# Moving the block transposes of a mixture-of-experts loop from VectorE to TensorE

## The diff under test

Both transposes of a block go to TensorE, as multiplications with the identity into PSUM: two of 128x128 for the token block (`h_block`, issued right behind gate and up of the block before) and one for `gact` (`turn_product`, issued behind down). VectorE copies the first result from PSUM to `hTb`, ScalarE the second to `aT`. On TensorE the wait of gate and up for `gact_ready` and that of down for `y_ready` go away, as the new order implies them. A transpose of 128x128 puts other rows on each partition, so the weights are read in another order: a partition's part of a piece is two runs of 4 KB where it was one of 8 KB; pieces, bytes and slots stay.

```diff
-        hTb = scratch("hTb", [P, KC, BT])
+        hTb = scratch("hTb", [P, KQ, NQ, BT])
-        aT = scratch("aT", [P, KF, BT])
+        aT = scratch("aT", [P, NQ, BT])
...
-            wg_v = w_gate[0].rearrange("(g e) (q h c) f -> e g h q (c f)", g=NG, h=2, q=P)
-            wu_v = w_up[0].rearrange("(g e) (q h c) f -> e g h q (c f)", g=NG, h=2, q=P)
-            wd_v = w_down[0].rearrange("(g e) (q h c) d -> e g h q (c d)", g=NG, h=2, q=P)
+            wg_v = w_gate[0].rearrange("(g e) (h j q c) f -> e g h q j (c f)", g=NG, h=2, j=2, q=P)
+            wu_v = w_up[0].rearrange("(g e) (h j q c) f -> e g h q j (c f)", g=NG, h=2, j=2, q=P)
+            wd_v = w_down[0].rearrange("(g e) (h j q) d -> e g h q j d", g=NG, h=2, q=P)
...
+            def act_at(n):
+                act.wait_ge(at_done, n + 1)
+                nc.scalar.activation(aT[:, :, :].rearrange("q j m -> q (j m)"), bank(2)[:, 0:P], CP).then_inc(at_ready, 1)
...
                     act_silu(n)
                     act_y(n, b, i)
+                    act_at(n)
                     store_y(n, b)
...
             def h_block(n):
-
-                dve.wait_ge(hc_ready, n)
-                V.transpose(hTb[:, :, :], hcur[:, :].rearrange("q (i k) -> q k i", k=KC)).then_inc(hbt_ready, 1)
...
+                dve.wait_ge(hbt_done, n)
+                V.tensor_copy(hTb[:, :, :, :].rearrange("q c j m -> q (c j m)"), bank(1)[:, 0:DQ]).then_inc(hbt_ready, 1)
+
+            h_block(1)
+            with dve.Fori(0, dve_blocks) as n:
                 dve.wait_ge(silu_ready, n + 1)
                 V.tensor_tensor(gact[:, :], sg[:, :], bank(0)[:, FQ:2 * FQ], MUL).then_inc(gact_ready, 1)
-
-            def turn_product(n):
-
-                dve.wait_ge(gact_ready, n + 1)
-                V.transpose(aT[:, :, :], gact[:, :].rearrange("q (i k) -> q k i", k=KF)).then_inc(at_ready, 1)
...
+            def h_block(n):
+
+                pe.wait_ge(hc_ready, n)
+                for c in range(KQ):
+                    ins = T.transpose(bank(1)[:, c * P:(c + 1) * P], hcur[:, :].rearrange("t (q c) -> t c q", c=KQ)[:, c, :], ident[:, :])
+                ins.then_inc(hbt_done, 1)
+
             def gate_up(n, s, r):
...
-                    if k == 0 and not isinstance(n, int):
-                        pe.wait_ge(gact_ready, n)
                     for j in range(NQ):
                         ins = T.matmul(ps[j * BT:(j + 1) * BT, 0, 0:2 * FQ].rearrange("q (a n) -> q a n", a=2),
-                                       hTb[:, k, :],
+                                       hTb[:, k % KQ, k // KQ, :],
                                        gu_w[s][:, :, k, j * FQ:(j + 1) * FQ],
                                        start=(k == 0), stop=(k == KC - 1))
                 ins.then_inc(gu_done, 1)
+                h_block(n + 2)
+
+            def turn_product(n):
+                pe.wait_ge(gact_ready, n + 1)
+                ins = T.transpose(bank(2)[:, 0:P], gact[:, :], ident[:, :])
+                ins.then_inc(at_done, 1)
...
                 gate_up(lo, s, r)
                 if s_before is not None:
                     down(lo, s_before, r_before)
+                turn_product(lo)
...
                         gate_up(n, s, r)
                         down(n, s, r)
+                        turn_product(n)
```

More of the change, by code:

```diff
@@ L337, in build_block @@
         hc_ready = sem("hc_ready")
+        hbt_done = sem("hbt_done")
         hbt_ready = sem("hbt_ready")
@@ L341, in build_block @@
         gact_ready = sem("gact_ready")
+        at_done = sem("at_done")
         at_ready = sem("at_ready")
@@ L470, in piece @@
                 if m < 4:
-                    dst = gu_w[s][:, m % 2, m // 2 * KH:(m // 2 + 1) * KH, :].rearrange("q c f -> q (c f)")
-                    src = (wg_v, wu_v)[m % 2][bass.ds(e, 1), g, m // 2, :, :]
-                else:
-                    dst = wd_w[s][:, (m - 4) * KF // 2:(m - 3) * KF // 2, :].rearrange("q c d -> q (c d)")
-                    src = wd_v[bass.ds(e, 1), g, m - 4, :, :]
-                sp.dma_start(dst, src.rearrange("a q n -> (a q) n")).then_inc(part_in[s][m], 16)
+                    dst = gu_w[s][:, m % 2, m // 2 * KH:(m // 2 + 1) * KH, :].rearrange("q (j c) f -> q j (c f)", j=2)
+                    src = (wg_v, wu_v)[m % 2][bass.ds(e, 1), g, m // 2, :, :, :]
+                else:
+                    dst = wd_w[s][:, (m - 4) * KF // 2:(m - 3) * KF // 2, :]
+                    src = wd_v[bass.ds(e, 1), g, m - 4, :, :, :]
+                sp.dma_start(dst, src.rearrange("a q j n -> (a q) j n")).then_inc(part_in[s][m], 16)
             sp.wait_ge(conv_out, HEADS)
@@ L512, in _ @@
             sp.wait_ge(tab_ready, 1)
-            sp.wait_ge(hbt_ready, 1)
+            sp.wait_ge(hbt_done, 1)
             for s in (RING_SLOTS - 1, RING_SLOTS):
@@ L744, in block_in @@
                 if not first:
-                    pool.wait_ge(hbt_ready, n)
+                    pool.wait_ge(hbt_done, n)
                 index(n + 2, b)
@@ L951, in store_y @@
             def store_y(n, b):
-                act.wait_ge(y_ready, n + 1)
+                act.wait_ge(y_ready, n)
                 for j in range(NQ):
@@ L957, in _ @@
             act.wait_ge(y_spare, 16)
-            nc.scalar.activation(yb[0][:, 0:1], epsv[:, :], CP).then_inc(y_ready, 1)
             act_silu(0)
+            act_at(0)
             for n in range(1, 3):
@@ L1289, in h_block @@
             def h_block(n):
-                dve.wait_ge(hc_ready, n)
-                V.transpose(hTb[:, :, :], hcur[:, :].rearrange("q (i k) -> q k i", k=KC)).then_inc(hbt_ready, 1)
-            def product(n):
+                dve.wait_ge(hbt_done, n)
+                V.tensor_copy(hTb[:, :, :, :].rearrange("q c j m -> q (c j m)"), bank(1)[:, 0:DQ]).then_inc(hbt_ready, 1)
+            h_block(1)
+            with dve.Fori(0, dve_blocks) as n:
                 dve.wait_ge(silu_ready, n + 1)
                 V.tensor_tensor(gact[:, :], sg[:, :], bank(0)[:, FQ:2 * FQ], MUL).then_inc(gact_ready, 1)
-            def turn_product(n):
-                dve.wait_ge(gact_ready, n + 1)
-                V.transpose(aT[:, :, :], gact[:, :].rearrange("q (i k) -> q k i", k=KF)).then_inc(at_ready, 1)
[L1303 to L1309, removed]
                 h_block(n + 2)
[L1311 to L1314, removed]
             for k in range(KP + KC):
@@ L1613, in gate_up @@
                 ins.then_inc(gu_done, 1)
+                h_block(n + 2)
[3 more added lines that the diff above has]
+                ins.then_inc(at_done, 1)
             def down(n, s, r):
                 pe.wait_ge(at_ready, n)
-                pe.wait_ge(y_ready, n)
                 for k in range(KF):
@@ L1627, in expert @@
             def expert(v, s, r, s_before=None, r_before=None):
-                lo = 0 if s_before is None else pe.value_load(bnd[0:1, bass.ds(v, 1)], min_val=1, max_val=MAXB)
+                lo = 0 if s_before is None else pe.value_load(bnd[0:1, bass.ds(v, 1)], min_val=0, max_val=MAXB)
                 hi = pe.value_load(bnd[0:1, bass.ds(v + 1, 1)], min_val=1, max_val=MAXB)
+                if s_before is None:
+                    h_block(1)
                 gate_up(lo, s, r)
@@ L1645, in _ @@
                 pe_blocks = expert(v, v % SLOTS, v // SLOTS, (v - 1) % SLOTS, (v - 1) // SLOTS)
-            pe.wait_ge(gact_ready, pe_blocks)
             keep_warm(1, 5).then_inc(gu_done, 1)
             down(pe_blocks, (NE - 1) % SLOTS, (NE - 1) // SLOTS)
+            keep_warm(1, 5).then_inc(at_done, 1)
+            pe.wait_ge(silu_ready, pe_blocks + 1)
             keep_warm(1, 5).then_inc(gu_done, 1)
             keep_warm(1, 5).then_inc(down_done, 1)
+            pe.wait_ge(at_ready, pe_blocks + 1)
+            keep_warm(1, 5).then_inc(at_done, 1)
             keep_warm(24, 5)
```

## The computation

```python
def block_ffn(args):
    xblk, e = args
    return (jax.nn.silu(xblk @ w_gate[e]) * (xblk @ w_up[e])) @ w_down[e]

# tokens are sorted by expert, each expert's rows are padded to whole blocks
yb = lax.map(block_ffn, (xb, block_expert)).reshape(P, D)
y = jax.ops.segment_sum(yb * buf_w[:, None].astype(yb.dtype), buf_tok, num_segments=T + 1)
```

## The kernel as it stood

| what | value |
|---|---|
| median of 3 runs | 1042.19 us (1042.03 to 1042.72) |
| the profiled execution | 1042.72 us, span 1040.8 us |
| mean granted TensorE clock | 0.948 |
| TensorE busy (PE) | 920.5 us, 88% |
| VectorE / ScalarE / GpSimd busy | 479.2 / 256.4 / 320.0 us |
| queue q1 (weights and other loads) | 246.43 MB, 59.3% of 16 engines |
| gate and up matmuls (L1609) | 5056 records, 314.4 us busy, 64.6 us idle before |
| down matmuls (L1623) | 2528 records, 158.3 us busy |
| VectorE transposes L1292, L1301 | 657 ns and 423 ns each |

### Profiler output for the unedited kernel

How to read it: one execution, slowest core, us unless ns; L and a number is a source line. 1 busy time by engine, 2 the same in 40 slices (tenths; PEclk the granted TensorE clock), 3 DMA queues, 4 the chain that set the end, 5 groups by cost and what they waited for, 6 DMA issues and landing times.

```text
span 1040.8 us, 24819 instructions
## 1 busy us (share of the span) xinstructions
PE 920.5 (88%) x9634; PEld 650.4 (62%) x9634; DVE 479.2 (46%) x782; ACT 256.4 (25%) x401; POOL 320.0 (31%) x374
## 2 busy tenths in 40 slices
PE   5999999799998887989979888699896899599996
PEld 4887777378886455656747555456654565387774
DVE  4299999965544511211212111112121124799864
ACT  4246354531111000111101111011110013265652
POOL 3096594800000131222212222122221124333531
PEclk9999999899998898999999989989998899799998
DMA  8211500653029599999999999999999997823111
GB/s 241 81 41 42 182 1 7 234 215 131 39 103 396 219 380 413 419 413 408 417 417 404 399 418 413 408 416 418 411 413 407 399 356 248 304 71 132 66 55 46
DMA packets 72251, 275.37 MB, mean 265 GB/s; under 512 B 11500, under 2 KB 35112, under 8 KB 47536
## 3 DMA queue, kind: packets, MB, share of 16 engines
q1 hardware_dynamic: 50192, 246.43, 59.3%
q0 software_dynamic: 6624, 17.29, 5.0%
q10 hardware_dynamic: 15360, 10.51, 3.1%
HBM read 257.66 MB, written 23.07 MB: 270 GB/s over the span
## 4 chain that ended last, share of the span: by engine, by line
DMA 46%; PE 29%; DVE 17%; issue 4%; ACT 1%; POOL 1%; SPq 0%; POOLq 0%; ACTq 0%; DVEq 0%
DMA gu_w<-in_w_gate_dram 21%; DMA gu_w<-in_w_up_dram 12%; DMA wd_w<-in_w_down_dram 10%; PE ps L378 7%; PE ps L380 7%; PE ps L379 7%; DVE ps L1100 6%; PE ps L1609 3%; DMA wcs<-in_w_in_dram 2%; DMA xh<-h_dram 1%; DVE xh L1370 1%; PE ps L1552 1%; PE ps L1623 1%; DVE yt L1372 1%; DVE diag L1069 1%
## 5 line engine op out<-in xcount | busy, mean ns | idle before, releaser
L1609 PE MATMUL ps<-gu_w,hTb 128*32 128x256 f32 x5056 | 314.4, 398 | 64.6 <-DMA gu_w<-in_w_up_dram 32.2
L1609 PEld LDWEIGHTS ps<-gu_w,hTb 128*32 128x32 f32 x5056 | 192.8, 114 | 173.4 <-issue 95.8
L1292 DVE STREAM_TRANSPOSE hTb<-hcur 128x256 f32<-128x256 f32 x80 | 52.5, 657 | 343.9 <-PE ps L1609 339.0
L1623 PE MATMUL ps<-wd_w,aT 128*32 128x256 f32 x2528 | 158.3, 383 | 0.0
L1623 PEld LDWEIGHTS ps<-wd_w,aT 128*32 128x32 f32 x2528 | 97.6, 112 | 45.8 <-issue 3.7
L1100 DVE SCALAR_TENSOR_TENSOR ps<-uT,prm,ps 128x512 f32<-128x512 f32 x184 | 122.3, 746 | 0.0
L714 POOL COPY gidx<-gtab 128x1 int32 (+1 forms) x82 | 15.2, 185 | 344.9 <-DVE hTb L1292 304.1
L939 ACT ACTIVATE sg<-ps 128x128 f32<-128x128 f32 x81 | 22.6, 279 | 341.1 <-PE ps L1609 335.8
L719 POOL DMA_INDIRECT hblk<-h_dram,gidx x82 | 84.1, 1025 | 71.3 <-POOL hcur L747 68.7
L378 PE MATMUL ps<-xTh,wch 128*128 128x512 f32 x192 | 77.8, 405 | 4.3 <-DVE wcl L1038 4.3
L380 PE MATMUL ps<-xTh,wcl 128*128 128x512 f32 x192 | 75.3, 392 | 0.0
(11 more groups left out here) (222 smaller groups left out, 1171.5 us busy)
## 6 DMA issues: line engine op xcount, KB each, us to landing
wd_w<-in_w_down_dram SPq DMA_DIRECT2D x64, 1024.0 KB, 8.4
gu_w<-in_w_gate_dram SPq DMA_DIRECT2D x64, 1024.0 KB, 8.2
gu_w<-in_w_up_dram SPq DMA_DIRECT2D x64, 1024.0 KB, 8.6
y_dram<-yb ACTq DMA_DIRECT2D x320, 32.0 KB
wcs<-in_w_in_dram SPq DMA_DIRECT2D x12, 512.0 KB, 4.4
xh<-in_x_dram SPq DMA_DIRECT2D x4, 1024.0 KB, 10.0
wor<-in_w_out_dram SPq DMA_DIRECT2D x4, 1024.0 KB, 8.1
xh<-in_x_dram SPq DMA_DIRECT2D x2, 2048.0 KB, 7.8
```

The costliest lines, as they stand in the source:

```text
L1292: V.transpose(hTb[:, :, :], hcur[:, :].rearrange("q (i k) -> q k i", k=KC)).then_inc(hbt_ready, 1)
L1609: ins = T.matmul(ps[j * BT:(j + 1) * BT, 0, 0:2 * FQ].rearrange("q (a n) -> q a n", a=2), hTb[:, k, :], gu_w[s][:, :, k, j * FQ:(j + 1) * FQ],
L1623: ins = T.matmul(ps[j * BT:(j + 1) * BT, 3, 0:DQ], aT[:, k, :], wd_w[s][:, k, j * DQ:(j + 1) * DQ], start=(k == 0), stop=(k == KF - 1))
```

## Timing with the edit

Slower: a run takes 0.84% more time than it did.

| | kernel before | kernel after |
|---|---|---|
| median, timed side by side (11 runs each) | 1043.86 us | 1054.85 us |
| lowest to highest | 1041.15 to 1047.71 | 1047.23 to 1058.46 |
| span of the profiled execution | 1040.8 us | 1048.5 us |
| mean granted TensorE clock in it | 0.948 | 0.973 |

The ratio is 1.0084, with a 95% interval of 1.0057 to 1.0111: the change costs 0.84%, some 9 us. (The means of the two rows of runs lie 8.8 us apart, the medians 11.0; the profiled execution after took 1050.56 us and is one of the faster ones.)

What follows compares the result with a forecast made beforehand. The prediction took weight transfers to bound the expert stage, with TensorE the limit only in its last nine blocks. It added 4.5 us for transposes and 6 us for loads to 1042.2, about 1052 us, between 1039 and 1066.

Steps and rivals of the forecast that it cites:

- Bound by transfers before: Expert stage: weight transfers limit the kernel until 813 us, at 412 GB/s; TensorE limits only from there to about 860 us.
- VectorE's relief buys nothing: Expert stage: taking two transposes (0.66 and 0.42 us a block) off the mostly idle VectorE gains no time.
- the new copies by VectorE and ScalarE: Hand-overs of the transposed blocks: they fit beside 1.73 us of down and 3.45 us of gate.
- The new loads: Expert weight loads: 4 KB runs move 3% less than 8 KB; half of that over 435 us gives +6 us.
- The price of a transpose on TensorE: Each expert block: 0.10 us per transpose, with the switch of stationary tile 0.3 to 0.7 us for three, say 0.5.
- The idle time absorbs it but for a tail of nine blocks, +4.5 us: Expert stage: 59.2 us of TensorE idle time hides the transposes; only the last nine blocks show them, about +4.5 us.
- The sum: Whole kernel: 1042.2 us plus 4.5 for the transposes plus 6 for the loads gives about 1052 us.
- The other side, unbroken reading that makes the loads faster: Weight loads: unbroken order lifts 412 GB/s by 2%, 435 us shrink by 9, kernel about 1037 us; chance of faster 0.16.

## Afterwards

### Why the total was right and several of its steps were not

The forecast was slower, 1052 us from 1042 (a ratio of 1.009), and 1.0084 was measured. The main cause of the outcome is that the change lengthens two paths that run side by side through the expert stage. Before, the weight transfers alone held the stage; cutting each 8 KB run of a partition into two of 4 KB slowed them from 412 to 404 GB/s. At the same time a block on TensorE went from 5.18 to 6.15 us, which makes TensorE's path about as long as that of the transfers. The new loads alone, with the transposes left on VectorE, gave a ratio of 1.0098 (1.0063 to 1.0132). The transposes on TensorE alone, with the loads left as they were, gave 1.0066 (1.0037 to 1.0094). Both together have 1.0084 (1.0057 to 1.0111) and not the sum: the stage ends with the later of the two. Which is the later in most executions is not shown, as the intervals overlap; in the profiled one it was TensorE, by 1.57 us.

**Bound by transfers before: right.** From 400 to 800 us the engines moved 412 GB/s at a busy share of 1.02, TensorE had 59.2 us of idle time ahead of gate and up, and the next stage was held by `wpr`, a load behind the last weights. GpSimd waited 12.51 us for it. The last results of the experts cost it nothing: their last store was issued at 877 us, and when GpSimd had converted the weights, the gather followed after 0.16 us.

**VectorE's relief buys nothing: right.** Its busy time from 400 to 800 us fell from 79.96 to 37.96 us, and between 385 and 880 us TensorE waited for it neither before nor after. Nor does TensorE wait there for the new copies by VectorE and ScalarE, which the forecast had expected to fit beside the matmuls.

**The new loads: right in kind, too small.** The forecast compared a stretch with 8 KB runs (428 GB/s) with another transfer that has 4 KB runs (416), took half of that difference and came to +6 us. Measured alone the new loads cost 0.98% of 1044.6 us, 10 us, with an interval of 7 to 14. Two things were in it. The rate over the stage fell by 2%, not 1.5% (435 us x 0.02 = 9 us). And the row taken for 4 KB runs understated it: that transfer made 416, but the weights, with the same 4 KB, 410 in the stretch that had made 428. The Trainium skill, DMA: Bandwidth & Descriptors, "Why small descriptors are slow (HBM only)", gives a fixed overhead of about 3 cycles a packet beside one cycle per 32 bytes; an estimate from it is 262 cycles for two packets of 4 KB against 259 for one of 8 KB, 1.2%. The same section names 32 bytes of descriptor metadata for each DMA operation, which by a like estimate is 0.4% more. The direction agrees with this trace. The size, some 1.6%, is a little below the 2% of the stage (412 to 404) and well below the 4% of the stretch that holds hardly anything but weight loads (428 to 410). What makes up the rest, no run here shows.

**The price of a transpose on TensorE: half of what it is.** The forecast took the pace of eight transposes in a row, 0.10 us each, and allowed 0.5 us a block for three with the switch. The block went from 5.18 to 6.15 us, 0.97 more. From start to start the two in a row take 0.43, the single one 0.26, and the rest is the matmuls on either side: gate and up from 3.45 to 3.60, down from 1.73 to 1.86. Those matmuls are no slower (3.66 and 1.93 us a group, as before), but the group behind them began 0.2 us ahead of their end before and begins 0.06 us ahead of it now. Two further transposes put right behind the first two added only 0.24 us, 0.12 each, which is nearly the pace of the long row. So the pace was read rightly, and it is the wrong figure for short, isolated groups. The forecast's own range for the three, 0.3 to 0.7 us a block, lies below the 0.97 measured. The Trainium skill, TensorE: Matmul & The Clock Gate, "Part 4: PE-mode transpose", tells of about 275 ns for one of 128x128 in bf16 within a kernel. These here are in float32, and the trace agrees as an order of size: the record of one in the long row lasts 273 ns, that of the single one 328 ns, of which 0.26 us count from start to start.

**"The idle time absorbs it but for a tail of nine blocks, +4.5 us": wrong, and this is the step that failed.** The forecast let TensorE's idle time hide the transposes everywhere but in the last nine blocks, behind the last wait for a weight load. Two errors stood in it and hid each other.

First, the work is larger than what could hide it. It is 0.97 us x 79 blocks = 77 us. Of the 59.2 us of idle time only 32.2 were waits for weight loads, and they fell to 0.2; of the other 27.0 us, 19.2 are still there. From its first gate and up to its last down TensorE took 505.5 us before (363.57 to 869.07) and 521.0 after (361.87 to 882.82), 15 us more. About 39 of the 77 us went into idle time (59.2 to 20.3). The 23 us left by subtraction went with the clock, by an estimate: the mean granted clock from 400 to 800 us was 0.96 before and 0.99 after. So TensorE is a second limit. In the profiled execution the chain of work that ended last goes over weight loads up to 681 us and over TensorE's blocks behind that; with the loads left in runs of 8 KB TensorE waits for none between 385 and 880 us. Doing the two block transposes twice, 19 us of work more, made the kernel 2.1 points slower (ratio 1.0296), where a tail of nine blocks would have shown 2 us. Leaving one of them out, with the loads left in runs of 8 KB, brought the ratio from 1.0066 to 1.0004.

Second, the tail of the kernel before was not on the path: TensorE ended its blocks at about 869 us, and the gather of results started only at 881.55, held by the load of `wpr` and its conversion. The tail of nine blocks was read off TensorE's timeline, but what waits at its end was not looked at.

**The sum: wrong in form, and near the truth by luck.** 4.5 + 6 was a sum of terms on one path. The runs show a maximum: 0.98% and 0.66% alone, 0.84% together, where a sum would be 1.64%. In the profiled execution the transfers' path ended 5.9 us later than before and TensorE's results 1.57 us after that path; these are two ends side by side, and the gather went by the second. Each term alone was too small (6 us for 10 measured, 4.5 for 7), and adding them counted one too many. The two errors cancelled: 10.5 us forecast, 8.8 measured.

**The other side, unbroken reading that makes the loads faster: ruled out.** The forecast's rival was that reading each piece in one unbroken order lifts the 412 GB/s by 2%. With 8 KB runs in unbroken order the ratio was 1.0011 (0.9988 to 1.0033) at the same 412 GB/s.

### What to carry to other kernels

Where one engine is the limit and another has idle time, work moved to the idle one is free at most up to that idle time, and here only about two thirds of it could be filled (59.2 us, of which 20.3 were left). So multiply the price by all repetitions and compare, and then look at who waits at the end of the stage and for whom. Costs on two parallel limits are joined by the larger, not added. A layout that an operation asks for has its price in the transfers, and the price of a short group of matmuls is to be taken from a short group, together with the overlap that its neighbours lose.

### What the runs showed of the hardware that was not expected

- The rate of the loads depends on run length: from 340 to 345 us 429 to 434 GB/s in four profiles with 8 KB runs, 410 to 418 in three with unbroken 4 KB runs; over the stage 410 to 412 against 404. Gaps cost nothing with 8 KB runs (ratio 1.0011 without them, interval 0.9988 to 1.0033). With 4 KB runs and 4 KB gaps the stage made 395 GB/s, and the whole kernel was 2.4% slower than before, where unbroken 4 KB runs cost 1.0%.
- Matmuls with four column groups took no longer where full transposes stand between them, but they lost their overlap with the next group: 0.2 us of it before, 0.06 after, so that from start to start gate and up went from 3.45 to 3.60 us and down from 1.73 to 1.86. Why, no run tells.
- With the transposes on TensorE the times go with the granted clock: with the loads left in runs of 8 KB the fastest run (1043.62 us) had a mean clock of 0.979 and the slowest (1054.70) one of 0.963. The kernel before, beside them, had 0.939 to 0.957 and stayed within 1039.47 and 1047.18, also with the slower runs at the lower clocks. That the wider scatter comes from TensorE having less idle time would fit, but no run separates it.
